# Half gates between attention groups: high-part products first, the samples' step behind the gate

### What does this kernel compute?

```python
q, k, v, u, cq, gates = _split_in(x @ w_in)      # gates = sigmoid(z[..., 2304:]), three of 1024
o_a = _swa_prompt(q, k, v, sinks)                # sliding window, 16 heads, 4 blocks of 128
o_a_s = _swa_sample(q_s, k_s, v_s, cache_k, cache_v, sinks)
o_b = _multiscale_pool(u, pos, w_mix, scale)
o_c = _cross_attend(cq, mk, mv)                  # prompt; samples use cached memory keys/values
m = gates[0] * (o_a @ wa) + gates[1] * (o_b @ wb) + gates[2] * (o_c @ wc)
h = LN1(alpha * x + m @ wo)
out = LN2(alpha * h + HierMoE(h))                # 16 experts, top 2 inside one group of 4
```

### Which lines change?

In a half gate with early weights (`m < EARLY`) the products with the high part of the weights, 16 of the 24, come first and wait only for `hi_split`. The 8 products with the low part come last, behind the wait for `lo_split`. The half gate then adds the same 24 products in another order. The other half gates (`m >= EARLY`) keep their order. In every group the samples' step is called after the half gate instead of before it.

```diff
--- before.py
+++ after.py
@@ -1246,18 +1246,21 @@
                     pe.wait_ge(gate_out, m)
                 else:
                     pe.wait_ge(row_out, 3)
-                pe.wait_ge(lo_split, N_F + m // 2 + 1 if m < EARLY else N_G + 1)
                 out = ps[:, 6, 0:TH]
-                for k in range(KD):
-                    mh, ml = xk(xhi, k)[half], xk(xlo, k)[half]
-                    if m < EARLY:
-                        pe.matmul(out, cols(fhi, k), mh, start=k == 0, stop=False)
-                        pe.matmul(out, cols(flo, k), mh, start=False, stop=False)
-                        last = pe.matmul(out, cols(fhi, k), ml, start=False, stop=k == KD - 1)
-                    else:
-                        last = triple(out, A, (m - EARLY) // 2 * KD + k, mh, ml, k == 0, k == KD - 1)
-                    if k == KD - 1:
-                        last.then_inc(prod_ps, 1)
+                if m < EARLY:
+                    pe.wait_ge(hi_split, N_F + m // 2 + 1)
+                    for k in range(KD):
+                        pe.matmul(out, cols(fhi, k), xk(xhi, k)[half], start=k == 0, stop=False)
+                        pe.matmul(out, cols(fhi, k), xk(xlo, k)[half], start=False, stop=False)
+                    pe.wait_ge(lo_split, N_F + m // 2 + 1)
+                    for k in range(KD):
+                        last = pe.matmul(out, cols(flo, k), xk(xhi, k)[half], start=False, stop=k == KD - 1)
+                else:
+                    pe.wait_ge(lo_split, N_G + 1)
+                    for k in range(KD):
+                        last = triple(out, A, (m - EARLY) // 2 * KD + k, xk(xhi, k)[half], xk(xlo, k)[half],
+                                      k == 0, k == KD - 1)
+                last.then_inc(prod_ps, 1)
 
             def merge_gates(i):
                 pe.wait_ge(lo_split, 2 * i + N_G + 1)
@@ -1468,9 +1471,9 @@
                                 last = pe.matmul(ps[64 * s:64 * s + 64, 4, j * P:j * P + P], mkv[:, k, c:c + HD],
                                                  pt[:, k, (2 * s + j) * P:(2 * s + j) * P + P], start=k == 0, stop=k == 1)
                 last.then_inc(o_ps, 1)
-                sample(g)
                 if fill_after(g) is not None:
                     fill(fill_after(g))
+                sample(g)
 
             pe.wait_ge(con_in, 96)
             pe.wait_ge(sw_act, 3)
```

### What does the profiler show before the change?

The page is one execution under the profiler, slowest core; times in us unless marked ns, Lnnn a source line. Parts: engine busy times, 40 slices in busy tenths (PEclk is TensorE's granted clock), DMA queues, the critical chain, the costliest instruction groups (busy, mean ns, idle before and its releaser), DMA issues.

```text
span 872.6 us, 13809 instructions
## 1 busy us (share of the span) xinstructions
PE 821.9 (94%) x5373; PEld 718.7 (82%) x5373; DVE 530.0 (61%) x717; ACT 436.0 (50%) x582; POOL 166.8 (19%) x146
## 2 busy tenths in 40 slices
PE   7999999898999899999999995699999999999994
PEld 6999997786777799999998774587888888888882
DVE  4122248556557433333336435599999999999977
ACT  4312222556465532222232115277877877877864
POOL 0085014122222100000000253501121112110102
PEclk8999999999999999999999997599999999999998
DMA  9322210931022032222225247899999999999973
GB/s 324 137 97 96 89 33 25 335 125 50 26 98 91 25 110 91 90 90 91 91 96 183 69 166 262 314 423 397 400 399 383 391 400 401 391 382 399 399 176 99
DMA packets 38287, 179.79 MB, mean 206 GB/s; under 512 B 3935, under 2 KB 11775, under 8 KB 24126
## 3 DMA queue, kind: packets, MB, share of 16 engines
q1 hardware_dynamic: 32630, 159.22, 48.0%
q0 software_dynamic: 5600, 19.99, 8.2%
q10 hardware_dynamic: 16, 0.03, 0.0%
HBM read 164.65 MB, written 16.89 MB: 208 GB/s over the span
## 4 chain that ended last, share of the span: by engine, by line
PE 87%; DVE 6%; DMA 2%; issue 2%; ACT 1%; SPq 0%; DVEq 0%; POOL 0%; POOLq 0%; ACTq 0%
PE ps L1616 7%; PE ps L1238 7%; PE ps L1239 7%; PE ps L1617 7%; PE ps L1618 7%; PE ps L1240 7%; PE ps L1100 4%; PE ps L1101 4%; PE ps L1102 4%; PE ps L1643 3%; PE ps L1645 3%; PE ps L1644 3%; PE ps L1254 2%; PE ps L1324 2%; PE ps L1256 2%
## 5 line engine op out<-in xcount | busy, mean ns | idle before, releaser
L2131 DVE TENSOR_TENSOR elo<-eraw,ehi 128x2048 fp32r<-128x2048 f32 x96 | 218.0, 2291 | 26.2 <-ACT ehi L923 24.2
L923 ACT ACTIVATE ehi<-eraw 128x2048 fp32r<-128x2048 f32 x96 | 183.1, 1916 | 28.4 <-PE ps L1618 17.2
L1616 PE MATMUL ps<-ehi,xethi 128*128 128x512 f32 x256 | 103.2, 403 | 4.6 <-issue 3.3
L1617 PE MATMUL ps<-ehi,xetlo 128*128 128x512 f32 x256 | 101.2, 395 | 0.0
L1618 PE MATMUL ps<-elo,xethi 128*128 128x512 f32 x256 | 101.1, 395 | 0.0
L1100 PE MATMUL ps<-xhi,whi 128*128 128x260 f32 x256 | 73.2, 286 | 0.0
L1101 PE MATMUL ps<-xhi,wlo 128*128 128x260 f32 x256 | 73.0, 285 | 0.0
L1102 PE MATMUL ps<-xlo,whi 128*128 128x260 f32 x256 | 72.8, 284 | 0.0
L1238 PE MATMUL ps<-xhi,whi 128*128 128x260 f32 x256 | 72.5, 283 | 0.0
L1239 PE MATMUL ps<-xhi,wlo 128*128 128x260 f32 x256 | 72.2, 282 | 0.0
L1240 PE MATMUL ps<-xlo,whi 128*128 128x260 f32 x256 | 72.2, 282 | 0.0
(11 more groups left out here) (381 smaller groups left out, 2052.7 us busy)
## 6 DMA issues: line engine op xcount, KB each, us to landing
eraw<-w_gate_in SPq DMA_DIRECT2D x32, 1024.0 KB, 18.8
eraw<-w_up_in SPq DMA_DIRECT2D x32, 1024.0 KB, 18.9
eraw<-w_down_in SPq DMA_DIRECT2D x32, 1024.0 KB, 20.6
raw<-wz_in SPq DMA_DIRECT2D x7, 1024.0 KB, 5.2
late<-wm_in SPq DMA_DIRECT2D x8, 896.0 KB, 4.4
late<-wm_in SPq DMA_DIRECT2D x7, 704.0 KB, 4.0
fraw<-wm_in SPq DMA_DIRECT2D x8, 512.0 KB, 3.5
late<-wo_in SPq DMA_DIRECT2D x4, 1024.0 KB, 4.8
```

The lines of the kernel that those rows point to most:

```text
L923: ac.activation(ehi[s % 3][:, :], eraw[s][:, :], ACT.Copy).then_inc(ehi_ok, 1)
L1616: pe.matmul(ps[:, bank, :], hi[:, k, :], ehi[s[j]][:, w], start=k == 0, stop=False)
L1617: pe.matmul(ps[:, bank, :], lo[:, k, :], ehi[s[j]][:, w], start=False, stop=False)
L2131: ve.tensor_tensor(elo[s % 3][:, :], eraw[s][:, :], ehi[s % 3][:, :].bitcast(F32), ALU.subtract)\
```

### What were the times without the change?

| | us |
|---|---|
| time, median of 3 runs (lowest to highest) | 870.34 (870.07 to 871.21) |
| the profiled execution: its own time | 874.46 |
| its span in the trace | 872.6 |
| TensorE matmuls, busy | 821.9 (94% of the span) |
| TensorE weight loads, busy | 718.7 (82%) |
| VectorE, busy | 530.0 (61%) |
| ScalarE, busy | 436.0 (50%) |
| GpSimd, busy | 166.8 (19%) |
| TensorE's share of the chain that ended last | 87% |

### What happened to the run time?

Faster: a run takes 0.57% less time than it did.

With the change the kernel takes 865.78 us (median of 4 runs, 864.49 to 867.37) against 870.78 us before (870.07 to 871.81): 5.0 us less. The ratio is 0.9943 with a 95% interval of 0.9922 to 0.9963, that is 3.2 to 6.8 us less. The profiled execution took 867.37 us, its span is 865.5 us; like that of the kernel before (874.46 us) it lies above the median of its kernel.

The account below looks back on a forecast made before the run. TensorE was taken to set the pace in the 20 attention groups. Savings of 1.9, 4.0 and 2.5 us make 8.4, less 1.4 gives 7.0 us net: 863.3 us predicted, range 860.5 to 868.5.

Parts of the forecast that it names:

- A gate saves the wait, but at most the high part less the samples' step: Half gates waiting for flo: saving capped at 1.98 us less the step; five gates some 0.8 us each, 4.0 in all.
- The samples' own waits: Samples' step waiting for small VectorE results: its waits, 2.5 us together, fall behind a whole gate and should go.
- The first gate: First half gate of the attention groups: no samples' step ahead of it, so it should save about 1.9 us.
- The deduction: Attention groups: 1.4 us taken off, an estimate, for high parts ScalarE has late and key copies right before the next group.
- The rival of the prediction: Before next group's transposes: ScalarE's key copies delay its probabilities copy 0.8 us in twelve groups, 9.6 us; 872.9 us; slower 0.06.

### Why the time fell, and by what the prediction was off

**The main cause.** TensorE no longer stands still for the low part of the gate weights. Between 150 and 280 us of the span it waited 8.8 us for it before and 1.0 us after. With the new order of the products alone, the samples' step left where it was, the stretch from the scores of group 1 to the transpose behind the last group took 140.80 us, against 150.66 before and 143.69 with the whole change, and the kernel took 862.74 us against 872.2 us for the kernel before in the same runs. Moving the samples' step alone, with the old order, made the kernel 12.2 us slower. The order of the products is therefore the whole gain; the moved step takes 2.9 us of it back.

**A gate saves the wait, but at most the high part less the samples' step.** The forecast was that a half gate saves its wait for the low part, but no more than the 1.98 us of its products with the high part less the samples' step that no longer stands in front: some 0.8 us in each of five gates, 4.0 us together. The total came to 3.94 us, and the rule held group by group; the even 0.8 us did not, since the steps differ in length (us; a step is read from its first start to the beginning of the wait):

| group | 1 | 3 | 5 | 9 | 13 |
|---|---|---|---|---|---|
| wait for the low part, before | 1.10 | 1.11 | 1.55 | 0.55 | 2.13 |
| samples' step, before | 1.64 | 1.19 | 1.19 | 2.09 | none |
| 1.98 less the step | 0.34 | 0.79 | 0.79 | below 0 | 1.98 |
| shorter with the whole change | 0.37 | 0.81 | 0.87 | -0.03 | 1.92 |
| shorter with the order alone | 1.30 | 1.37 | 1.81 | 0.75 | 1.97 |

Group 9 in the kernel before, from the samples' step to the half gate: the step lasts until 230.96 us and outlasts the high part, so nothing could be saved there.

```profile
228.87 0.61 PE L1361 MATMUL ps<-kt,cqz 128*8 128x256 f32 x4
...
231.51 0.36 PE L1254 MATMUL ps<-xhi,fhi 128*128 128x260 f32 x1 [0.55 <-DVE flo L1938]
```

The limit is a matter of the move: with the step in front of the gate (last line of the table) the step and the high part cover the wait together. Four of the five groups then save 0.20 to 0.26 us more than the wait itself, which no run takes apart.

**The samples' own waits go.** The samples' step itself waited 1.6 and 0.9 us for VectorE, which the forecast counted as a gain of 2.5 us from the move. Groups 7 and 15, where these waits are, became 1.42 and 0.93 us shorter, 2.35 in all, and with the new order but the step in front of the gate they stayed at their old lengths (8.75 and 7.18 us). These two groups are the only ones where the move helps.

**The first gate.** Forecast 1.9 us, found 2.89. The forecast held only the wait for the low part. In the kernel before, the granted clock was 0.50 (1.2 GHz) in the 2.8 us behind that wait of 2.37 us; with the change only 0.2 us of the wait were left, and the clock was 1.00 from 152.0 to 158.0 us. When this gate alone was made to wait again, the wait and the low clock came back and it took 7.57 us in place of 4.43. In the kernel with only the samples' step moved, which has the same wait of 2.37 us at this gate, the clock stayed at 1.00 and the gate took 6.05 us; so 1.62 us are the wait, and 1.27 us are a low clock that came in two traces of three. The Trainium skill, "TensorE: Matmul & The Clock Gate", section "HAM oscillation — how this bites in real kernels", says that idle stretches between matmuls can throttle TensorE, so that what follows starts cold. The two traces with a clock of about 0.5 behind the wait of 2.37 us agree; the third, with the same wait and a clock of 1.00, shows that it does not always come.

**The deduction.** Forecast 1.4 us for high parts that come late and for key copies of ScalarE just before the next group. The groups that neither gain above covers became 2.2 us longer in all, and the reason was mostly another one. ScalarE's high part was late once, by 0.2 us, and the products with the values waited 0.8 us for VectorE's part of the probabilities against 0.5 before. Most of the loss came from where the step stands: seven even groups (2, 4, 6, 8, 10, 12 and 16), whose half gate meets no new weights, became 0.1 to 0.35 us longer, and returned to their old lengths (1.46 us in all) when in even groups the samples' step went back in front of the gate. In group 2 three seams add up to 0.33 of the 0.34 us: 0.10 us more from the products with the values to what follows them, 0.10 in the half gate and 0.13 in the step (1.08 us in place of 0.95). Why the seams cost this, no run takes apart. Of the rest, 0.4 us are group 14, where the products with the values waited 0.34 us for VectorE; with the order alone, the step in front of the gate, they waited just as long. The rival of the prediction, ScalarE's key copies that hold up its copy of the probabilities, did not show: TensorE waited for no such copy of ScalarE between 150 and 280 us.

**The sum.** First gate, five gates, samples' waits and other groups: 2.89 + 3.94 + 2.35 - 2.21 = 6.97 us in the profiled stretch, where 7.0 had been forecast. That they meet so closely is luck: the first gate gave 1.0 us more than forecast, through a low clock that had not been counted, and the deduction was 0.8 us too small. The timed runs show 5.0 us (3.2 to 6.8). Without the low clock the stretch would give 5.7 us, inside that interval. Where the clock fell is known of the profiled executions alone, but the mean granted clock of every run is on record, and the time goes with it: with the change 867.37 and 866.09 us at 0.973 and 0.975, 864.49 and 865.46 us at 0.977 and 0.979; before, in the runs taken beside the experiments, 874.3 to 874.6 us in three at 0.972 and 869.8 to 872.2 us in four at 0.976 and 0.977. Part of the scatter is thus the clock, and both profiled executions (0.972 and 0.973) are of the lower kind.

### What carries over to other kernels?

When a product of several parts waits for the part that is made last, put the products with the early parts first: they fill the wait, and the same matmuls run. Work that already covers a wait should stay in front of it; moved behind, it is paid for (with the old order of the products groups 3 and 5 grew by 1.17 and 1.11 us, with the new order the move took back 0.56 and 0.94 us of their gain). It is worth moving only in the places where it has a wait of its own (here groups 7 and 15; moving it there alone was not tried). An idle wait of some 2 us on TensorE can cost 1.3 to 1.5 us beyond itself, as the products behind it may run at half the clock.

### What did the runs show of the hardware that was not expected?

The granted clock after an idle wait is not settled by the length of the wait. In the kernel with the samples' step moved alone, waits of 2.56 us in groups 1 and 9 were followed by a clock of 0.50, and the half gates there took 4.38 and 4.57 us; a longer wait of 2.67 us in group 5 was followed by a clock of 1.00 and a half gate of 3.06 us. Of three waits of 2.13 us in the same trace, that in group 11 was followed by a low clock, those in groups 3 and 13 by 1.00. What decides it, these runs do not show.

The part ahead of the stretch, with the same code in every kernel, differs by up to 4.6 us between the six profiles: the scores of group 1 began at 148.79 us in one and at 153.35 in another. A part of that is the clock as well: between 16 and 20 us it was 0.52 in the kernel after and 1.00 in the one whose first gate waits:

```profile
16.00:20.00 4.00, 4.00 (x21) 4.00 (x20) 2.89 (x2) 2.30 (x2) 0.00 (x0) 0.52 1.10 298
```

```profile
16.00:20.00 4.00, 4.00 (x36) 4.00 (x35) 2.29 (x1) 1.41 (x2) 0.00 (x0) 1.00 1.08 313
```

A change of a few microseconds is therefore better read from the lengths of the groups, which repeat within 0.1 us where the code and the clock are the same, than from two whole executions.
